# The value product of a tile, ordered by operand part instead of by block

**Profiler page.** How to read it: one execution, slowest core, us unless ns; L and a number is a source line. 1 busy time by engine, 2 the same in 40 slices (tenths; PEclk the granted TensorE clock), 3 DMA queues, 4 the chain that set the end, 5 groups by cost and what they waited for, 6 DMA issues and landing times. The chain is left out here.

```text
span 1850.2 us, 40640 instructions; the slowest of 8 cores (1825.9 to 1850.2 us)
## 1 busy us (share of the span) xinstructions
PE 1522.6 (82%) x16906; PEld 1091.5 (59%) x16906; DVE 1117.7 (60%) x2012; ACT 783.3 (42%) x1380; POOL 437.6 (24%) x322
## 2 busy tenths in 40 slices
PE   3899999999679489999999999977867579679687
PEld 2666666555335367777777777767755345356444
DVE  5888888867476366666666666666634444144542
ACT  4556665553362144444444444433312222154431
POOL 0222222110037143333333333323211113100011
PEclk8999999999889689999999999988975689879889
DMA  6353344466572322232232223243333630180360
GB/s 171 102 180 135 133 137 132 138 222 195 201 231 103 101 82 74 81 93 71 70 92 72 71 71 82 59 132 104 105 109 126 190 126 30 51 249 1 105 186 25
DMA packets 135310, 214.64 MB, mean 116 GB/s; under 512 B 56060, under 2 KB 59020, under 8 KB 135128
## 3 DMA queue, kind: packets, MB, share of 16 engines
q1 hardware_dynamic: 135128, 212.05, 37.0%
HBM read 151.28 MB, written 60.74 MB: 115 GB/s over the span
## 5 line engine op out<-in xcount | busy, mean ns | idle before, releaser
L1573 ACT CAST a_tu<-a_pm 128x512 f16<-128x512 f32 x198 | 116.8, 590 | 252.5 <-PE a_pu L1385 252.5
L619 POOL TENSOR_TENSOR a_rn<-a_ss,a_minus_half 128x8 f32<-128x8 f32 x34 | 82.8, 2435 | 399.8 <-DVE a_ss L693 399.8
L789 PE MATMUL a_pk<-a_wk,a_mix_high 128*128 128x512 f32 x272 | 150.1, 552 | 22.8 <-DVE a_wk_low L829 19.3
L1705 DVE TENSOR_TENSOR a_sc<-a_psc,masks 128x512 f32<-128x512 f32 x136 | 87.7, 687 | 127.7 <-PE a_psc L1343 107.6
L1652 POOL TENSOR_TENSOR a_sc<-a_sc,masks 128x512 f32<-128x512 f32 x68 | 99.3, 1460 | 264.9 <-DVE a_sc L1705 264.9
L1383 PE MATMUL a_pm<-a_tu,a_mp 128*128 128x64 f16 x1584 | 125.4, 197 | 22.2 <-DVE a_mp L1745 22.2
L1745 DVE TENSOR_TENSOR a_mp<-a_pm,masks 128x512 f16<-128x512 f32 x198 | 128.3, 681 | 15.9 <-PE a_pm L1373 15.8
L1383 PEld LDWEIGHTS a_pm<-a_tu,a_mp 128*128 128x128 f16 x1584 | 108.5, 100 | 32.6 <-DVE a_mp L1745 27.5
L1385 PE MATMUL a_pu<-a_mp,a_tu 128*128 128x64 f16 x1584 | 124.7, 196 | 0.0
L1573 ACT CAST a_tu<-a_pu 128x512 f16<-128x512 f32 x198 | 118.2, 597 | 0.0
L1385 PEld LDWEIGHTS a_pu<-a_mp,a_tu 128*128 128x128 f16 x1584 | 106.1, 100 | 9.7
(11 more groups left out here) (441 smaller groups left out, 4226.5 us busy)
## 6 DMA issues: line engine op xcount, KB each, us to landing
factors<-a_stage SPq DMA_DIRECT2D x110, 256.0 KB, 2.7
a_wr<-in_a_w_in SPq DMA_DIRECT2D x8, 2048.0 KB, 10.2
a_xs<-in_x_tiles SPq DMA_DIRECT2D x21, 516.0 KB, 5.1
tok_b<-a_bh SPq DMA_DIRECT2D x34, 256.0 KB, 3.0
tok_k<-a_kh SPq DMA_DIRECT2D x34, 256.0 KB, 3.8
a_fac_a<-factors SPq DMA_DIRECT2D x17, 512.0 KB, 4.2
a_fac_t<-factors SPq DMA_DIRECT2D x17, 512.0 KB, 4.3
a_fac_k<-factors SPq DMA_DIRECT2D x17, 512.0 KB, 5.3
```

Source lines behind the costliest of these rows:

```text
L619: nc.gpsimd.tensor_tensor(rn[:, :], ss[:, :], minus_half[:, :].to_broadcast([P, HH]), ALU.pow).then_inc(rn_ready, 1)
L789: nc.tensor.matmul(out, high[:, j, :], w_high[:, j, cols], start=(j == 0), stop=False)
L1573: last = nc.scalar.copy(half_cols(tu[t % 2][:, group[g], i, :], b, i), src)
L1705: nc.vector.tensor_tensor(sc[:, 0:2 + t % 2:1 + t % 2, 4 * q + e:4 * q + 4:2, :], psc[e][:, :].rearrange("p (i n c) -> p n i c", i=2, n=2) ...
```

**Timings so far.**

- median of 3 runs: 1,846.01 us (1,841.28 to 1,847.27)
- the profiled execution: 1,851.94 us, its span 1,850.2 us on core 7
- TensorE busy, whole span: 1,522.6 us (82%)
- VectorE, ScalarE, GpSimd busy: 1,117.7, 783.3, 437.6 us
- TensorE busy, 700 to 1,100 us: 371.1 of 400 us, granted clock 1.00
- value products run: 663.4 to 1,186 us
- high value product (L1503): x208, mean 482 ns, 9.8 us idle ahead of it
- low value product (L1504): x208, mean 397 ns
- rough value product (L1505): x208, mean 390 ns

**Reference program.**

```python
dx = xprev - x
xr, xw, xk, xv, xa, xg = (x + dx * mu[j] for j in range(6))
...
v = xv @ w_in[2]
...
def step(S, inp):
    r_t, w_t, k_t, v_t, kk_t, a_t = inp
    sa = jnp.einsum('bhvk,bhk->bhv', S, -kk_t)
    S = (S * w_t[:, :, None, :] + sa[..., None] * (kk_t * a_t)[:, :, None, :]
         + v_t[..., None] * k_t[:, :, None, :])
    return S, jnp.einsum('bhvk,bhk->bhv', S, r_t)
```

**Change tried.** The high products of a half's eight blocks now come first, then the eight low ones, then the eight rough ones. Each part waits for its own operand alone, and the wait for the state sums stands ahead of the first part. There are 48 units of one product each in place of 16 units of three, spread over the same 16 places, so that each place still has three.

```diff
-            def values(t, h, j):
+            def values(t, h, part, j):
 
                 if j == 0:
                     if h == 0:
-                        pe.wait_ge(low_part_ready, t + 1)
-                        pe.wait_ge(rough_ready, t + 1)
-
-                    wait(pe, state_sum, t * 4)
+                        pe.wait_ge(*((high_ready, t + 1), (low_part_ready, t + 1), (rough_ready, t + 1))[part])
+                    if part == 0:
+                        wait(pe, state_sum, t * 4)
                 out, cols = pch[h][:, :], slice(h * HALF, (h + 1) * HALF)
-                nc.tensor.matmul(out, mix_high[:, j, :], wv[:, j, cols], start=(j == 0), stop=False)
-                nc.tensor.matmul(out, mix_low[:, j, :], wv[:, j, cols], start=False, stop=False)
-                last = nc.tensor.matmul(out, mix_rough[:, j, :], wv_low[:, j, cols], start=False, stop=(j == NB - 1))
-                if j == NB - 1:
+                left, right = ((mix_high, wv), (mix_low, wv), (mix_rough, wv_low))[part]
+                first, final = (part, j) == (0, 0), (part, j) == (2, NB - 1)
+                last = nc.tensor.matmul(out, left[:, j, :], right[:, j, cols], start=first, stop=final)
+                if final:
                     last.then_inc(v_filled, 1)
...
                 if t < PRE:
-                    spread([(values, t, h, j) for h in range(2) for j in range(NB)], *V_SLOTS)
+                    spread([(values, t, h, part, j) for h in range(2) for part in range(3) for j in range(NB)], *V_SLOTS)
```

**Predicted.** TensorE, 93% busy where the change acts, was taken as the bound; from 1,846.01 us, the removed 9.8 us wait counted for nearly nothing and cheaper weight loads for 3.4 us, giving likeliest 1,843 us, range 1,836 to 1,849 us.

**Outcome.** Run time stayed within half a per cent, down by 0.35%.

| | before | after |
|---|---|---|
| median of 22 runs each | 1,849.28 us | 1,843.49 us |
| ratio of after to before | | 0.9965, 95% interval 0.9953 to 0.9977 |
| profiled execution, span of its slowest core | 1,851.94 us, 1,850.2 us | 1,846.27 us, 1,844.6 us |
| steady tile of the third stage, core 7 | 41.84 us | 41.36 to 41.38 us |
| first tile with value products, core 7 | 40.84 us | 39.10 us |

The kernel is 0.35% faster (0.23% to 0.47%): 0.0035 x 1,849 = 6.5 us, between 4.3 and 8.7. The median of before has moved from 1,846.01 us to 1,849.28 us because 19 more runs were added. The ratio leaves out the runs in which a die of four cores had a lower clock and took longer, and it is what counts.

The account below looks back on a forecast made before the run.

Parts of the forecast that it names:

- main argument: Third stage's tiles: TensorE, starting value products 0.7 us earlier, would wait 1.2 us instead of 0.5 for VectorE's masked product.
- The removed wait: Ahead of a tile's first value product: 9.8 us of idle over 13 tiles goes, nearly none of it gained in the end.
- The fast case of about 1,833 us: VectorE's queue ahead of the masked product does not absorb the early start; faster by over 0.3% had chance 0.25.
- The openings: Four of a tile's 16 places open with a rough product, saving 0.05 to 0.08 us of load each, 3.4 us in all.
- long runs of four-byte operands: Value products of four-byte operands following each other in the new order: should cost nothing more.
- a change too small to call: Whole kernel: likeliest 1,843 us, with chance 0.66 of a change within 0.3%.
- Its rival for slower: Four-byte loads behind four-byte value products exposed, 0.08 us for 20 products a tile, 21 us, 1,867 us; slower had chance 0.09.
- The step of "about 43 us" for a tile: Stretch from 700 to 1,100 us, where the change acts: a tile takes about 43 us.

**Why the prediction was right in its main argument and short by one term.**

**The main cause.** The kernel became 0.35% faster (ratio 0.9965, 0.9953 to 0.9977) mainly because four of the 16 places between the matrix inverse's short products, each filled with three value products, now open with a bfloat16 (rough) product instead of a four-byte one, and only to a small part because TensorE waits less. In the kernel with the new order and the old waits a steady tile (any of the 13 after the first) takes 41.37 us, as in the changed kernel; with the new waits but a four-byte product opening every place it takes 41.77 us, against 41.84 before; with four rough openings as well it takes 41.44 us. On core 7 the stretch from the first to the last of the 13 tiles is 6.9 us shorter, against 6.5 us (4.3 to 8.7) for the kernel: 5.2 us in steady tiles and 1.7 us in the first. The first tile went from 40.84 to 39.10 us; with the new order and the old waits it took 40.22 us, so 0.6 us of it comes of the order and 1.1 us of the shorter wait. That the load of the opening product's stationary operand is the reason is argued from the loads' durations and from which product opens; no run changed a load alone.

**The removed wait is absorbed: right for steady tiles, with the first tile left out.** The prediction said that the 9.8 us of idle time ahead of the first value product would turn into idle time ahead of VectorE's masked product, from 0.5 to 1.2 us a tile, since VectorE reaches it through an unbroken queue (state decay, score masks, masked product) that no value product feeds. The trace after shows 1.28 us there, and 15.4 us in all where it had been 6.3. The check from the other side: with VectorE's decay moved behind the masked product the same waits decide between 39.95 us and 40.69 us a tile, 0.74 us. The argument left out the first tile, in which VectorE updates nothing from a tile before; there the shorter wait was worth 1.1 to 1.3 us on five of the eight cores and nothing on three. The fast case of about 1,833 us, in which nothing is absorbed, was not seen.

**The openings: right, and at the upper end in size.** The prediction put 0.05 to 0.08 us on each of the four places that now open with a rough product, since short float16 products hide no load and a four-byte operand's load takes 191 ns against 95. Four openings alone took a tile from 41.77 to 41.44 us, 0.08 each; eight openings in the second half of the kernel before took it from 41.84 to 41.27 us, 0.07 each. On such loads the Trainium skill has a rule, in "TensorE: Matmul & The Clock Gate", section "Weight-path perf modes — Fast Weight Load (FWL) and DoubleRow": the fast load is on for full 128-column weights of a type that is not FP32, and was measured at about twice the speed. In the ratio of the two loads the trace agrees: 191 to 95 ns is a factor of 2.0. No run here shows that this mode is what makes the difference.

**The step that failed: the sum had only this one term.** The prediction took 3.4 us (13 tiles, four openings each, 0.065 us an opening) for the whole change and counted nothing else in the order, but for long runs of four-byte operands, which it put at no cost. Measured is 0.47 us a tile, not 0.26. The rest divides into two equal parts, if the kernels are put in this order: 0.07 us a tile is already there when a four-byte product opens every place but rough products follow each other in pairs (41.84 to 41.77), and another 0.07 us comes when the pairs become runs of three (41.44 to 41.37). The openings account for the other 0.33, where the sum had 0.26. In the first tile the shorter wait, which the sum put at nothing, adds up to 1.3 us. The likeliest time, 1,843 us, is near the measured 1,843.49 us partly because the median of before rose by 3 us when more runs were added; as a difference, 3.4 us was forecast and 6.5 us measured, and "a change too small to call" did not hold, since the interval excludes no change. The prediction's chance of 0.66 lay on a change within 0.3%, while the measured 0.35% lies just outside, with an interval that spans the bound.

**Its rival for slower: not seen.** It was that each four-byte load behind a four-byte product would be exposed by 0.08 us, 21 us in all, for 1,867 us. Places of three four-byte products take 0.78 to 0.80 us, like the mixed places before, so none of the 0.08 us is added behind the first product of a place, as the first stage's rows had suggested. The step of "about 43 us" for a tile was careless: it is 41.84 us. No term depended on it.

**What to carry to other kernels.**

Before a shorter wait is counted as a gain, follow each engine to the next point where it meets another: if that engine's queue up to there has no gap and does not depend on the work that got earlier, the wait only moves, and it pays as soon as that queue is made shorter (here by moving 1.39 us of work behind the point, which took the changed kernel from 0.35% to 1.3% below the kernel before). When long products fill gaps between short ones, let the one whose stationary operand loads fastest open the gap, for the others can then load behind a long product; here this was worth 0.07 to 0.08 us an opening. And where a tile repeats to a hundredth of a microsecond, the distance of the same instruction in two tiles settles what whole-kernel times with an interval of 0.2% cannot.

**What the runs showed of the hardware.**

- A run of three rough products of 512 columns takes 0.64 us, 0.213 us each at the full granted clock (2.4 GHz), where three that open with a four-byte product take 0.76 to 0.80, and a rough one ahead of two four-byte ones 0.68 to 0.71. The Trainium skill, in "TensorE: Matmul & The Clock Gate", section "Back-to-back issue gap", gives N / 2.4 + 2.5 ns for what it calls the isolated gap of a single product, 216 ns for 512 columns, and about 131 ns for each product of a sustained stream of loads and products. The trace agrees with the first within 3 ns for rough behind rough; it does not agree with the second, and the measured 213 ns decides.
- A four-byte product behind another keeps the next one waiting for 0.23 to 0.24 us (in the kernel before, a low product starts at 933.80 us and the product behind it at 934.04) even where the load has a whole product to hide behind. This was not expected; together with the openings it accounts for a place of rough products alone being the cheapest. Why a four-byte product costs these 0.02 us more was not isolated.
- Where a rough product opens a place, in a kernel that put it first in eight of the 16 places, the four-byte product behind it shows a start 0.03 us after it (923.98 and 924.01) and then 0.42 us until the next. The two together take 0.45 us, about the sum of the 0.21 and 0.24 us above: in such a pair the second recorded start can hardly be the start of the work, and only sums over a place should be read.
